# A hybrid decoder step: routing tile by tile on rows before the norm, with a direct token table for the first four expert pairs

**Profile.** One profiled execution on the slowest core, in us unless ns is written; L12 is line 12 of the kernel. 1 busy time (PEld: TensorE's weight loads), 2 busy tenths in 40 slices (PEclk: granted clock), 3 DMA queues, 4 the chain that ended last, 5 costly groups with the idle time before them and its releaser, 6 DMA issues.

```text
span 643.6 us, 10433 instructions
## 1 busy us (share of the span) xinstructions
PE 604.2 (94%) x4204; PEld 484.7 (75%) x4204; DVE 301.0 (47%) x591; ACT 150.9 (23%) x305; POOL 71.0 (11%) x75
## 2 busy tenths in 40 slices
PE   5999999999998999899999999999986899999984
PEld 5999776789975665799999999988876555555431
DVE  5434452544427767624435545465468122222237
ACT  4101011210046345700002121221020322323222
POOL 0101400300032000000000000000002133322115
PEclk9999999999999999999999999999979899999998
DMA  9635211346406727232343321199186899999865
GB/s 346 223 94 165 71 66 66 108 154 207 140 2 197 203 56 221 63 99 71 127 149 119 126 66 54 55 395 415 70 314 240 327 403 418 415 416 413 323 244 215
DMA packets 46383, 126.38 MB, mean 196 GB/s; under 512 B 6305, under 2 KB 19745, under 8 KB 42114
## 3 DMA queue, kind: packets, MB, share of 16 engines
q1 hardware_dynamic: 40288, 114.10, 49.0%
q0 software_dynamic: 4752, 8.93, 3.8%
q10 hardware_dynamic: 1298, 2.73, 1.1%
HBM read 116.49 MB, written 17.43 MB: 208 GB/s over the span
## 4 chain that ended last, share of the span: by engine, by line
PE 83%; DVE 7%; DMA 4%; ACT 3%; issue 2%; SPq 0%; POOLq 0%; DVEq 0%; ACTq 0%
PE ps L747 9%; PE ps L745 9%; PE ps L746 9%; PE ps L1163 9%; PE ps L740 6%; PE ps L1178 4%; PE ps L830 4%; PE ps L832 3%; PE ps L831 3%; PE ps L1038 3%; PE ps L1039 3%; PE ps L1037 2%; PE ps L1103 2%; PE ps L1104 2%; PE ps L1105 2%
## 5 line engine op out<-in xcount | busy, mean ns | idle before, releaser
L745 PE MATMUL ps<-xa_hi,w_hi 128*128 128x272 f32 x496 | 143.4, 289 | 0.9 <-DVE o_parts L1791 0.9
L747 PE MATMUL ps<-xa_hi,w_lo 128*128 128x272 f32 x496 | 143.3, 289 | 0.0
L746 PE MATMUL ps<-xa_lo,w_hi 128*128 128x272 f32 x496 | 142.7, 288 | 0.0
L1601 DVE CAST w_hi<-w_ring 128x1024 fp32r<-128x1024 f32 x49 | 35.2, 718 | 139.5 <-PE ps L747 66.3
L745 PEld LDWEIGHTS ps<-xa_hi,w_hi 128*128 128x128 f32 x496 | 93.4, 188 | 2.1 <-issue 2.0
L746 PEld LDWEIGHTS ps<-xa_lo,w_hi 128*128 128x128 f32 x496 | 93.4, 188 | 0.0
L747 PEld LDWEIGHTS ps<-xa_hi,w_lo 128*128 128x128 f32 x496 | 93.2, 188 | 0.0
L1603 DVE TENSOR_TENSOR w_lo<-w_ring,w_hi 128x1024 fp32r<-128x1024 f32 x49 | 61.7, 1259 | 1.7
L1163 PE MATMUL ps<-arena,work 128*64 128x256 f32 x416 | 52.8, 390 | 2.2 <-ACT work L1438 2.2
L1542 POOL DMA_INDIRECT work<-x_rows,idx_i x13 | 13.3, 1026 | 324.2 <-DVE idx_i L2015 296.1
L1163 PEld LDWEIGHTS ps<-arena,work 128*64 128x64 f32 x416 | 31.3, 140 | 16.8 <-ACT work L1438 2.7
(11 more groups left out here) (311 smaller groups left out, 986.4 us busy)
## 6 DMA issues: line engine op xcount, KB each, us to landing
w_ring<-w_tiles SPq DMA_DIRECT2D x52, 512.0 KB, 3.7
arena<-experts SPq DMA_DIRECT2D x26, 1024.0 KB, 13.8
arena<-experts SPq DMA_DIRECT2D x26, 512.0 KB, 16.8
arena<-kT_pool SPq DMA_DIRECT2D x16, 256.0 KB, 3.1
out<-arena SPq DMA_DIRECT2D x4, 1024.0 KB, 6.2
arena<-v_pool SPq DMA_DIRECT2D x16, 256.0 KB, 3.0
arena<-token_rows SPq DMA_DIRECT2D x8, 512.0 KB, 7.1
arena<-w_out SPq DMA_DIRECT2D x5, 512.0 KB, 4.4
```

Source lines behind the costliest of these rows:

```text
L745: mm(out, w_hi[b][:, w], x_hi[:, k_x, cols], start=start, stop=False)
L746: mm(out, w_hi[b][:, w], x_lo[:, k_x, cols], start=False, stop=False)
L747: return mm(out, w_lo[b][:, w], x_hi[:, k_x, cols], start=False, stop=stop)
```

**Timings so far.**

| what | before |
|---|---|
| time, median of three | 644.87 us |
| the profiled execution's own time | 645.41 us |
| its span | 643.6 us |
| mean granted TensorE clock | 0.988 of full speed |
| TensorE busy | 604.2 us (94%) |
| VectorE busy | 301.0 us (47%) |
| mean DMA rate over the span | 196 GB/s |
| chain that ended last: TensorE, VectorE, DMA | 83%, 7%, 4% |

**Computes.**

```python
def decoder_layer(x, ...):
    y, st = token_mixer(x, ...)                       # merged branches, ending in  merged @ w_out
    x = layer_norm(ALPHA * x + y, ln1_g, ln1_b)       # "x1"
    x = layer_norm(ALPHA * x + hier_moe(x, ...), ln2_g, ln2_b)

def layer_norm(x, g, b):
    mu, var = mean(x), mean((x - mu) ** 2)
    return (x - mu) * rsqrt(var + LN_EPS) * g + b

def hier_moe(x, ...):
    t = x.reshape(B * L, D)
    g_logit = t @ w_rg + b_rg                         # 4 groups
    g_idx = argmax(g_logit);  g_w = softmax(g_logit)[g_idx]
    e_logit = (t @ w_re + b_re)[g_idx]                # 8 experts of that group
    e_val, e_idx = top_k(e_logit, 2)
    e_w = softmax(e_val) * g_w
    hid = silu(t @ w_eg) * (t @ w_eu)                 # 1024 -> 128, for the chosen experts
    return sum over the two chosen:  e_w * (hid @ w_ed)
```

**Patch.** The tiles are worked in the order 0, 4, 1, 2, 3. The router weights are multiplied by the norm's gain and centred ahead of time, so that TensorE turns rows before the norm and VectorE scales the logits by the row's inverse deviation. Each tile's choice, ranks and share of a token table for the first eight experts (four pairs) follow as its logits come, between the matmuls of later tiles; the last tile's come behind the projection. The table of all slots, and the weights of the choices, are formed behind the gate and up matmuls of pair 0. The last tile's x1 is stored from the ScalarE queue, the twelfth expert is loaded when the first four stores have landed, and five more when the last y is done.

```diff
+MARK = 1024
+QUICK = 4
+ORD = (0, 4, 1, 2, 3)
...
-            for t in range(TT):
-                if t == TT - 1:
-                    sp.wait_ge(s_y, TT)
-                    for s in range(3, 8):
-                        load_parts(s, experts_d[s])
-                sp.wait_ge(s_x1, t + 1)
+            for i in range(TT - 1):
+                t = ORD[i]
+                sp.wait_ge(s_x1, i + 1)
                 rows = P if t < 4 else NS
                 sp.dma_start(x1_d[t * P:t * P + rows], x_tm[0:rows, t, :]).then_inc(s_x1s, 16)
-            sp.wait_ge(s_gx[0], 16)
-            sp.wait_ge(s_x1t, TT)
-            sp.wait_ge(s_x1s, 16 * TT)
+            sp.wait_ge(s_x1s, 16 * (TT - 1))
             load_parts(11, experts_d[11])
+            sp.wait_ge(s_y, TT)
+            for s in range(3, 8):
+                load_parts(s, experts_d[s])
...
+            def ranks(i):
+                pe.wait_ge(s_msk, picked_by(("pick", i)))
...
+                for c in range(2):
+                    mm(rank_of[:, i], before, chosen[:, c, i], start=i == 0 and c == 0, stop=c == 1, skip_group_check=True)
+                for c in range(2):
+                    m = mm(rank_of[:, i + 1:TT + 1], ones, chosen[:, c, i:i + 1].to_broadcast([P, TT - i, NE]),
+                           start=False, stop=i == TT - 1 and c == 1, skip_group_check=True)
+                m.then_inc(s_pre, 1)
+
+            def first_tables(i, pairs=range(QUICK), step="slots"):
+                pe.wait_ge(s_msk, picked_by((step, i)))
+                for n in pairs:
+                    m = mm(first_table[:, 0, 0] if n == 0 else first_table[:, 1, n - 1],
+                           first_oh[i % 3][:, n].rearrange("p e r -> p (e r)"), token[:, i],
+                           start=i == 0 and n < 2, stop=i == TT - 1, skip_group_check=True)
+                m.then_inc(s_pre, 1)
...
+                        if (i, half, k) == (3, 0, 4):
+                            router(1)
+                            turn_rows_of(2)
+                        elif (i, half, k) == (4, 0, 4):
+                            turn_rows_of(3)
+                        elif (i, half, k) == (4, 1, 4):
+                            ranks(2)
+                            ranks(3)
+                            turn_rows_of(4, range(4))
+                        elif (i, half, k) == (4, 1, 6):
+                            first_tables(0)
...
+                        if i == 2:
+                            router(0)
+                        elif i == 3:
+                            router(2)
+                        elif i == 4:
+                            router(3)
+                            ranks(0)
+                            ranks(1)
...
-            router(TT - 2)
-            turn_x1(TT - 1)
-            router(TT - 1)
...
+            router(4, range(4))
+            turn_rows_of(4, range(4, KD))
+            first_tables(1)
+            router(4, range(4, KD))
+            first_tables(2)
+            first_tables(3)
+            stay_active(10)
+            ranks(4)
+            first_tables(4, range(1), "first")
+            first_tables(4, range(1, QUICK))
+            stay_active(14)
...
-            pe.wait_ge(s_idx, 1)
             turn_tokens(0, 0, 16)
             for n in range(PAIRS):
                 u = n % 2
                 pe.wait_ge(s_xc, n + 1)
                 gate_up(pair_slots(n), u, lambda s: (s_e[pair_slots(n)[s]], 16 * ((2 * n + s) // SLOTS + 1)))
+                if n == 0:
+                    choice_weights()
+                    all_slots()
                 turn_tokens(n + 1, (n + 1) % 4, 16 * ((n + 1) // 4 + 1))
+                if n == 1:
+                    pe.wait_ge(s_row, 1)
...
+            std(4, P)
+            act.wait_ge(s_x1, TT)
+            act.dma_start(x1_d[ORD[4] * P:(ORD[4] + 1) * P], x_tm[:, ORD[4], :]).then_inc(s_ln1, 16)
...
-            pool.wait_ge(s_x1s, 16 * TT)
-            pool.wait_ge(s_idx, 1)
+            pool.wait_ge(s_x1s, 16 * (TT - 1))
+            pool.wait_ge(s_ln1, 48)
...
+                if n < QUICK:
+                    pool.wait_ge(s_qi, 1 if n == 0 else 2)
+                elif n == QUICK:
+                    pool.wait_ge(s_idx, 1)
+                gather(xg[n % 4], (idx_q if n < QUICK else idx_i)[:, n:n + 1], s_gx[n % 4])
...
+            def pick(i):
...
+                v.scalar_tensor_tensor(lg, ps[0:r, 6, i * 36:(i + 1) * 36], lsd[0:r, i:i + 1], br[0:r], ALU.mult, ALU.add
+                                       ).then_inc(s_msk, 1)
...
+                L(tr_(gm, gl, AX, ALU.max))
+                L(v.scalar_tensor_tensor(gk, gl, gm, C("ramp", r)[:, 0:NG], ALU.is_ge, ALU.add))
+                L(tr_(gt, gk, AX, ALU.max))
+                L(ts_(pn, gk, gt, -BIG, ALU.is_lt, ALU.mult))
...
+                L(v.max(top, e))
+                L(v.scalar_tensor_tensor(key, e, top[:, 0:1], C("ramp", r), ALU.is_ge, ALU.add))
+                L(v.scalar_tensor_tensor(key, e, top[:, 1:2], key, ALU.is_ge, ALU.add))
+                L(v.max(k8, key))
+                tt_(chosen[0:r, :, i], key.unsqueeze(1).to_broadcast([r, 2, NE]),
+                    k8[:, 0:2].unsqueeze(2).to_broadcast([r, 2, NE]), ALU.is_equal).then_inc(s_msk, 1)
...
+            norm_tile(3)
+            dve.wait_ge(s_yh, 1)
+            y_rows(4, 0).then_inc(s_yu, 1)
+            dve.wait_ge(s_yu, TT)
+            half_stats(4, 0)
+            pick(3)
+            for i in range(4):
+                first_slots(i)
+            dve.wait_ge(s_y, TT)
+            y_rows(4, 1).then_inc(s_yu, 1)
+            dve.wait_ge(s_yu, TT + 1)
+            L(half_stats(4, 1))
+            row_moments(4)
...
+            L(normed(4))
+            inverse_std(4, P)
+            shifted(4)
+            pick(4)
+            first_slots(4, 0, 1)
+            first_tokens(0, 1, "first")
...
+            first_slots(4, 1, QUICK)
+            first_tokens(1, QUICK, "table")
```

More of the change, by code:

```diff
@@ L72 @@
        ("fold", 4 * SL),
-       ("before", P), ("ones", P), ("iota", P), ("fold2", CAP), ("i4", NG), ("i8", EPG), ("e64", NE), ("tokid", 2 * TT), ("valid", TT), ("iv", OVT), ("eps", 1)]
+       ("before", P), ("ones", P), ("tokid", 2 * TT), ("iota", P), ("fold2", CAP), ("ramp", NE), ("e64", NE),
+       ("lim", QUICK - 1), ("iv", OVT), ("eps", 1)]
 CO = {}
@@ L91, in constants @@
     put("ident", P, np.eye(P))
-    put("before", P, (p[:, None] < p[None, :]))
+    put("before", P, (p[:, None] < p[None, :]) - MARK * np.eye(P))
     put("ones", P, np.ones((P, P)))
@@ L120, in constants @@
     put("fold2", P, p[:, None] % CAP == np.arange(CAP)[None, :])
-    put("i4", P, np.tile(np.arange(NG), (P, 1)))
-    put("i8", P, np.tile(np.arange(EPG), (P, 1)))
+    put("ramp", P, np.tile(-np.arange(NE) / 64.0, (P, 1)))
     put("e64", P, np.tile(CAP * np.arange(NE), (P, 1)))
-    tok = p[:, None] + P * np.arange(TT)[None, :]
-    put("tokid", P, np.stack([np.where(tok < T, tok + c_ * T - EMPTY, 0) for c_ in range(2)], 1))
-    put("valid", P, tok < T)
+    put("lim", P, np.where(p == 0, T - 1, EMPTY)[:, None] * np.ones((1, QUICK - 1)))
+    tok = p[:, None] + P * np.array(ORD)[None, :]
+    held = np.stack([np.where(tok < T, tok + c_ * T - EMPTY, 0) for c_ in range(2)], 1)
+    put("tokid", P, held)
     put("iv", P, np.tile(np.arange(OVT), (P, 1)))
@@ L203, in hybrid_step @@
         xa_hi, xa_lo = under(0, [("xa_hi", [P, KD, T]), ("xa_lo", [P, KD, T])])
[L204 to L207, removed]
+        oh_lo, oh_hi = under(4096, [("slot_in_pair", [P, 2 * TT, P]), ("pair_of_slot", [P, 2 * TT, EVEN])])
+        first_oh1, first_oh2, chosen = under(7168, [("first_slots1", [P, QUICK, 2, CAP]), ("first_slots2", [P, QUICK, 2, CAP]),
+                                                    ("chosen", [P, 2, TT, NE])])
         wo_late, m_hi = under(0, [("w_out_late", [P, 3, 2, D]), ("merged_hi", [P, 2, KD, P])])
@@ L231, in hybrid_step @@
         assert CO["cmask"][0] + 2 * D <= CO["sdecay"][0]
+        first_oh0, = under(3200, [("first_slots0", [P, QUICK, 2, CAP])])
         cst = sb("cst", [P, NCONST])
@@ L255, in hybrid_step @@
         oTs = tile3(spare + 896, 4, NS)
+        earlier, = under(0, [("earlier", [P, 2 * P + 2 * TT])])
         lg_s = sb("lg_s", [P, NS + PAST])
@@ L267, in hybrid_step @@
         ln_b = scratch[:, 1024:2048]
[L268 to L269 removed]
+        rtr = work[:, 5376:6400]
+        logs = cst[:, 3712:3712 + TT * 36].rearrange("p (t n) -> p t n", t=TT)
+        picks = work[:, 8512:8704]
         nmax, ssum = small[:, 0, 0:8], small[:, 1, 0:8]
         nmax_s, ssum_s = small[:, 0, 8:9], small[:, 1, 8:9]
[L274 removed]
         gmv = sb("gmv", [P, RH * 4 + 1, 2])
@@ L282, in hybrid_step @@
         row_f = sb("row_f", [P, COLS])
-        past_f, tok_f, sixty_f = (work[:, at:at + COLS] for at in (6656, 6688, 6720))
+        past_f, tok_f, sixty_f = (work[:, at:at + COLS] for at in (6272, 6304, 6336))
         row_i = sb("row_i", [P, COLS], I32)
@@ L419, in hybrid_step @@
```

(257 more changed lines are left out.)

217 lines of the change are left out of this document (80 added, 137 removed).

**After the run.** New time over old: 1.0102, so slower.

The changed kernel takes 651.91 us (median of 4; 651.63 to 652.03) against 644.85 us for the kernel before: 1.0102 times as long, 95% interval 1.0083 to 1.0121. It is slower by 7 us. The span of the profiled execution grew from 643.6 to 649.9 us.

A forecast was written before the change was run, and what follows sets the result against it. Bound by TensorE up to the last output projection, then a serial stretch to the first gather, with the pairs following one for one. Gather 6.5 us earlier, less 2 us in pair 0, gave 4.5 us: 640.4 us, between 635.5 and 645.5.

The forecast's parts named there:

- The last y: End of the output projection, when the last half of y is read: forecast near 475.5 us, from 470.2 before.
- The added matmuls: On TensorE before the last y: router pass 1.71 us, one and a half transpose sets at 0.87, small matmuls 2 us.
- From the last y to the tokens: Norm, one tile's choice, rank, slots, table and token read after the projection: 10 us, near 485.5, against 24 before.
- The last store: Store of the last x1, in its own queue, forecast to land about when the first tokens come, near 485.5 us.
- The first gather: First gather of token rows, under five expert loads: 6 to 7 us plus 1 to issue, landing near 493.
- Pair 0: First pair of experts: the slot table and weights moved into it were to cost TensorE 2 us there.
- the held-up store: Slower case: last x1 store, held up by five loads, lands at 498, gather about 503, time 650 us; slower 0.11.

**Why the prediction was wrong: two waits that the order of the work set.**

The change was forecast to bring 4.5 us (640.4 us); it cost 7 (651.9 us). The main cause is the order of the work in two places, and not the new routing: with the sample tile's transposes on TensorE half a projection tile earlier, and the five expert loads behind the landing of the last x1 store, the same routing took 641.55 us, 0.9943 of the kernel before (0.9922 to 0.9965).

- **The last y**, the last half of the projection's output, read by VectorE. Forecast near 475.5, from 470.2 plus the added matmuls; it came at 479.95. The added matmuls were sized well: with the transposes moved, the projection ended at 475.3. What failed was taking TensorE's own work for the whole term. Norming a tile overwrites the rows that TensorE must turn first, and the sample tile's turn stood behind a whole projection tile. VectorE waited 5.3 us there and did nothing that stood behind: the first tile's logits, out of TensorE at 437, were read at 446.4. The next tile's residual sum stood behind it too, and TensorE then waited 5.3 us in all, 2.9 for that sum and 2.4 for the logits' reads. With the transposes alone moved the kernel took 646.4 us, 1.0006 of the kernel before where the whole change has 1.0102. The forecast counted what TensorE was given to do, and had no term for a wait of TensorE on VectorE or of VectorE on TensorE.

- **From the last y to the tokens**, the row numbers that the first gather needs. Forecast 10 us, measured 8.4 us. Right in kind and a little too long. It no longer mattered, since the gather then waited for the last store.

- **The last store**, which writes the last tile's normed rows, 512 KB, and which the gather needs. Forecast to land about when the tokens are ready, because it has its own queue; it took 8.4 us beside the five loads and 2.6 us without them, and landed at 492.9, 4.5 us behind the tokens. With the loads behind its landing and nothing else changed the kernel took 647.6 us, 1.0032 of the kernel before. The step that failed is the belief that another queue keeps it apart from the loads. The Trainium skill, "DMA: Bandwidth & Descriptors", section "Issuing engines are not separate DMA queues", says that transfers started by different engines run on the same 16 DMA engines and interleave; the 8.4 against 2.6 us here agree.

- **The first gather.** Forecast 6 to 7 us under the loads, with 1 us to issue; it took 8.9 from its start, and 4.56 with the loads out of the way. The mechanism was right and the size was 2 us short: the median under load in the kernel before, 8.0 us, was on record and was shaded down without a reason.

- **Pair 0**, the first pair of experts. Forecast 2 us for the slot table and the weights of the choices, moved into it. From its first transposes to the gate and up matmuls of pair 1 it took 12.4 us instead of 9.5. The moved matmuls took 1.55 us; the transposes took 1.95 us instead of 1.08, and the gate and up matmuls 5.61 instead of 5.04. With the moved matmuls put back ahead of the gather it took 10.4 us, 2.0 less, since the gate and up matmuls were then 5.09 us. So the 2 us hold as what the move costs, and the 0.9 us for which the forecast had no term are the slower transposes: the granted clock was 0.50, the 1.2 GHz level, from late in the 8.3 us idle wait ahead of them until about 510. With that wait filled with matmuls the transposes took 1.08 us, but the gate and up matmuls still 5.36. What would keep them at the higher level stays open.

The terms add up: 9.75 us at the last y, less 6.5 on the way to the first transposes, and 2.9 in pair 0 make 6.15, and pair 1 starts 515.26 - 509.11 = 6.15 us later. The pairs and the tail then add 0.15 of the 6.3 us in the span. Against the forecast, which had pair 1 4.5 us earlier, 4.45 us of the miss are the last y, 5.3 the way from there to the first transposes, and 0.9 pair 0.

The forecast named the held-up store as the strongest way to lose, at 650 us, with a chance of 0.11 for slower. That priced a store of 17 us, as in the kernel before, where the store was queued behind the five loads, and a last y on time; the loss came from a store of 8.4, a gather of 8.9 and a last y that was 4.5 us late. The old kernel did not pay for the loads because its routing was slow: 24 us passed from the last y to the tokens (470.2 to 494.0). Its last store, queued behind the loads, landed at 493.0, a microsecond ahead of them, and by then the loads were nearly through: the DMA engines were busy 0.28 of the time from 490 to 494 us (the last columns are granted clock, DMA share, GB/s), and the gather took 4.47 us.

```profile
490.00:494.00 4.00, 2.45 (x20) 2.36 (x21) 3.01 (x13) 0.00 (x0) 0.00 (x0) 1.00 0.28 108
```

The shorter chain uncovered the loads. Nor can they simply be put off: with all five behind the first gather, the rows came 8 us earlier and the pairs waited 7.9 us for weights (654.3 us).

**What to carry to other kernels.**

When a change shortens a compute chain, price its transfers again: whatever the long chain had hidden now shares the DMA engines with the store and the gather that set the end, and the small urgent transfer has to be placed ahead of the bulk, neither beside it nor so far ahead that the bulk comes late. When work is woven between engines that each keep to the order of the program, follow each wait to the instruction that ends it and look at what stands in front of that one in its queue: here eight transposes of 0.6 us, placed half a tile too late, cost 4.6 us at the end of the projection. A term sized from a row "under load" should be taken at that row.

**What the runs showed that was not expected.**

A 512 KB store took 2.6 us alone and 8.4 us beside loads from another queue, and 7.9 us when two loads were queued instead of five, so it was hardly shorter for the fewer loads. Issued ahead of the loads in their own queue it took 3.0 us; in the kernel before, a store of 128 KB issued behind them in that queue had taken 17.4 us. And with the idle wait ahead of the first pair filled with matmuls the granted clock was 1.00 from 499 to 504 us, through the end of that wait and the transposes, but not in the 3 us from 506 on, where it was 0.50 with TensorE busy throughout.
